# Windowed attention on three 64 by 64 units a block, in one tile shape

### Which function is being tuned?

```python
delta = qpos[:, :, :, None] - kpos[:, :, None, :]     # block of 128 queries, 256 keys
allowed = (delta >= 0) & (delta < WINDOW)             # WINDOW = 128
s = einsum('bnqhgd,bnkhd->bnhgqk', qb, kw) / sqrt(64) - slopes * delta
s = where(allowed, s, NEG_BIG)
p = softmax(concatenate([s, sink], -1))[..., :-1]
a = einsum('bnhgqk,bnkhd->bnqhgd', p, vw)
y_attn = (a * silu(g_attn)) @ w_o_attn
```

### Which lines change?

Of the eight 64 by 64 pieces of a head's 128 by 256 scores, the window leaves out two. The kernel now computes three units of 64 query columns for each key half: the previous tile for the first queries, the current tile for the second queries, and a third unit that has the current tile for one half and the previous tile for the other. The units fill banks 0 and 1 (two each) and half of banks 2 and 3. Every attention product is a 64 by 64 tile. Values and sums share banks 4 and 5, one bank for each query half, and products of different row halves that add to the same columns are kept apart by waits of TensorE on its own signal "rows". Between these waits stand the bias and score products of a later block, where there are any. ScalarE takes three exponentials a block. VectorE's sum over key tiles is gone, and its bias tables are built in the new layout.

```diff
+    def table_units(kh, t, n):
+        return bias_tables[:, kh].rearrange("p t w -> p (t w)")[:, t * 256:(t + n) * 256]
+
...
-            def scores(B):
-                tg, bl = B // 4, B % 4
+            def biased(B):
+
                 if B == 0:
                     e.wait_ge(S("ident"), 1)
                     e.wait_ge(S("bias"), 1)
-                    e.wait_ge(S("biasP"), 6)
+                    e.wait_ge(S("biasP"), 2)
+                for j in range(4):
+                    banks.open(e, ("s", B, j), j, "exp", 3 * B + (j + 1, j + 1, 3, 3)[j])
+                for j in range(4):
+                    r = slice(64 * (j % 2), 64 * (j % 2) + 64)
+                    t, n = ((0 if B > 0 else 1), 2) if j < 2 else ((3 if B > 0 else 4), 1)
+                    for kh in range(2):
+                        e.matmul(bank(j, 0, 256 * n)[64 * kh:64 * kh + 64, :], lhsT=ident[r, r], rhs=table_units(kh, t, n)[r, :],
+                                 start=True, stop=False, tile_position=(r.start, 64 * kh))
+
+            def products(B, units):
+
+                tg, bl = B // 4, B % 4
+                if B == 0:
                     e.wait_ge(S("khalo"), 1)
                 if bl == 0:
                     e.wait_ge(S("q"), 4 * tg + 4)
                     e.wait_ge(S("k"), tg + 1)
-                for kcb in range(2):
-                    t = 1 if kcb == 1 else (2 if B == 0 else 0)
+                for unit in units:
                     for g in range(2):
-                        banks.open(e, ("s", B, kcb, g), 2 * kcb + g, "exp", 4 * B + 2 * kcb + g + 1)
-
-                    for g in range(2):
-                        for r in (0, 64):
-                            o = (r + 64 * g) % 128
-                            e.matmul(bank(2 * kcb + g)[o:o + 64, :], lhsT=ident[r:r + 64, r:r + 64],
-                                     rhs=bias_tables[r:r + 64, t, g * 512:(g + 1) * 512], start=True, stop=False,
-                                     tile_position=(r, o))
-                for kcb in range(2):
-                    kcol = B * 128 + kcb * 128
-                    for g in range(2):
-                        b = 2 * kcb + g
-                        e.matmul(v3(bank(b)), lhsT=kT[g * 64:(g + 1) * 64, kcol:kcol + 128],
-                                 rhs=qT[tg % 2][g * 64:(g + 1) * 64, :, bl * 128:(bl + 1) * 128],
-                                 start=False, stop=True, tile_position=(64 * g, 0)).then_inc(S("bank%d" % b), 1)
-
-            def attend(B):
-                banks.open(e, ("l", B), 5, "lsum", B + 1)
-                if keys_added(B):
-                    for g in range(2):
-                        e.wait_ge(S("expS"), ADDS_AT(B, g))
-                        ins = e.matmul(bank(5)[g * 64:(g + 1) * 64, :], lhsT=ones_bf[:, 0:64], rhs=expS[(ADDS_AT(B, g) - 1) % 3],
-                                       start=True, stop=True, tile_position=(0, 64 * g))
-                else:
-                    for kcb in range(2):
-                        for g in range(2):
-                            e.wait_ge(S("exp"), 4 * B + 2 * kcb + g + 1)
-                            ins = e.matmul(bank(5)[g * 64:(g + 1) * 64, :], lhsT=ones_bf[:, 0:64], rhs=expT[B % 2][g][kcb],
-                                           start=kcb == 0, stop=kcb == 1, tile_position=(0, 64 * g))
-                ins.then_inc(S("bank5"), 1)
-                banks.open(e, ("o", B), 4, "og", B + 1)
+                        b = g if unit < 2 else 2 + g
+                        lo = 256 * (unit if B > 0 else 1 - unit) if unit < 2 else 0
+                        for kh in range(2):
+                            kcol = B * 128 + 64 * kh + (0, 128, 128 * (1 - kh))[unit]
+                            qcol = bl * 128 + (0, 64, 64 * kh)[unit]
+                            ins = e.matmul(v3(bank(b, lo, lo + 256)[64 * kh:64 * kh + 64, :]), lhsT=kT[g * 64:(g + 1) * 64, kcol:kcol + 64],
+                                           rhs=qT[tg % 2][g * 64:(g + 1) * 64, :, qcol:qcol + 64],
+                                           start=False, stop=unit > 0, tile_position=(64 * g, 64 * kh))
+                        if unit > 0:
+                            ins.then_inc(S("bank%d" % b), 1)
+
+            def scores(B):
+                biased(B)
+                products(B, (0, 1, 2))
+
+            def attend(B, first=None, second=None):
+
+                ex = expT[B % 2]
+                own, other = (256, 0) if B == 0 else (0, 256)
+
+                def prev(g, r):
+                    return ex[g][r, own:own + 256]
+
+                def cur(g, r):
+                    return ex[g][r, other:other + 256]
+
+                def mixed(g, r):
+                    return ex[2][r, g * 256:(g + 1) * 256]
+
+                def values(kh, g, block, qh, src, start, stop):
+                    r = slice(64 * kh, 64 * kh + 64)
+                    return e.matmul(bank(4 + qh, 0, 256)[g * 64:(g + 1) * 64, :], lhsT=vtok[r, B + block, g * 64:(g + 1) * 64],
+                                    rhs=src(g, r), start=start, stop=stop, tile_position=(64 * kh, 64 * g))
+
+                def sums(kh, g, qh, src, start, stop):
+                    r = slice(64 * kh, 64 * kh + 64)
+                    return e.matmul(bank(4 + qh, 256, 512)[g * 64:(g + 1) * 64, :], lhsT=ones_bf[r, 0:64],
+                                    rhs=src(g, r), start=start, stop=stop, tile_position=(64 * kh, 64 * g))
+
+                for h in range(2):
+                    banks.open(e, ("a", B, h), 4 + h, "og", B + 1)
                 if B == 0:
                     e.wait_ge(S("khalo"), 2)
                 if B % 4 == 0:
                     e.wait_ge(S("v"), B // 4 + 1)
-                e.wait_ge(S("exp"), 4 * B + 4)
-                for kcb in range(2):
-                    for g in range(2):
-                        ins = e.matmul(bank(4)[g * 64:(g + 1) * 64, :], lhsT=vtok[:, B + kcb, g * 64:(g + 1) * 64],
-                                       rhs=expT[B % 2][g][kcb], start=kcb == 0, stop=kcb == 1, tile_position=(0, 64 * g))
-                ins.then_inc(S("bank4"), 1)
+                e.wait_ge(S("exp"), 3 * B + 3)
+                for g in range(2):
+                    values(0, g, 0, 0, prev, True, False)
+                    values(1, g, 1, 1, cur, True, False)
+                for g in range(2):
+                    values(0, g, 1, 0, mixed, False, False)
+                    ins = values(1, g, 0, 1, mixed, False, False)
+                ins.then_inc(S("rows"), 1)
+                if first is not None:
+                    first()
+                e.wait_ge(S("rows"), 2 * B + 1)
+                for g in range(2):
+                    values(0, g, 1, 1, cur, False, True)
+                    values(1, g, 0, 0, prev, False, True)
+                for g in range(2):
+                    sums(0, g, 1, cur, True, False)
+                    ins = sums(1, g, 0, prev, True, False)
+                ins.then_inc(S("rows"), 1)
+                if second is not None:
+                    second()
+                e.wait_ge(S("rows"), 2 * B + 2)
+                for g in range(2):
+                    sums(0, g, 0, prev, False, False)
+                    sums(1, g, 1, cur, False, False)
+                for g in range(2):
+                    for h in range(2):
+                        ins = sums(h, g, h, mixed, False, True)
+                        if g == 1:
+                            ins.then_inc(S("bank%d" % (4 + h)), 1)
 
...
+            def attend_and_scores(B, n):
+
+                attend(B, lambda: biased(n), lambda: products(n, (0, 1, 2)))
+
             scores(0)
             raw_k(1, 7)
-            attend(0)
-            scores(1)
+            attend_and_scores(0, 1)
             stats_unit(1, 6)
             raw_q(1, 0, 6)
             raw_q(1, 1, 7)
-            attend(1)
-            scores(2)
+            attend_and_scores(1, 2)
             raw_q(1, 2, 6)
             raw_q(1, 3, 7)
-            attend(2)
-            scores(3)
+            attend_and_scores(2, 3)
             stats_unit(2, 6)
             v_unit(1, 7)
-            attend(3)
-            scores(4)
+            attend_and_scores(3, 4)
 
...
             for B in range(4, 16):
                 tg, bl = B // 4, B % 4
@@ -687,34 +741,32 @@
                     scores(B + 1)
                     ga_unit(tg, 2)
                     ga_unit(tg, 3)
-                    attend(B)
+                    attend_and_scores(B, B + 2)
                 elif bl == 1:
-                    scores(B + 1)
                     if n < NTG:
                         k_unit(n)
                         v_unit(n, side())
                     else:
                         for hd in range(4):
                             mem_k(hd)
-                    attend(B)
+                    attend_and_scores(B, B + 2)
                 elif bl == 2:
-                    scores(B + 1)
                     if n < NTG:
                         q_unit(n, 0)
```

(124 more changed lines are left out.)

15 lines of the change are left out of this document (3 added, 12 removed).

### Where does the old version spend its time?

The page is one execution under the profiler, slowest core; times in us unless marked ns, Lnnn a source line. Parts: engine busy times, 40 slices in busy tenths (PEclk is TensorE's granted clock), DMA queues, the critical chain, the costliest instruction groups (busy, mean ns, idle before and its releaser), DMA issues.

```text
span 645.9 us, 11402 instructions; the slowest of 8 cores (643.4 to 645.9 us)
## 1 busy us (share of the span) xinstructions
PE 622.0 (96%) x3719; PEld 290.3 (45%) x3719; DVE 329.2 (51%) x526; ACT 308.2 (48%) x534; POOL 104.4 (16%) x151
## 2 busy tenths in 40 slices
PE   7889999999999999999999999999999999999995
PEld 5434434444445545444444444444444444444442
DVE  6758676675244666554534333334444434444445
ACT  4697878663246667688673222221222221222224
POOL 7010001060002032100002111222122121212210
PEclk9999999999999999999999999999999999999999
DMA  8969606581663744397089902010040000411114
GB/s 244 321 203 142 219 1 101 96 130 42 151 137 87 159 120 96 68 160 141 1 128 154 109 1 81 19 65 33 35 163 33 0 33 34 162 66 66 59 40 162
DMA packets 23543, 65.63 MB, mean 102 GB/s; under 512 B 2624, under 2 KB 12096, under 8 KB 20544
## 3 DMA queue, kind: packets, MB, share of 16 engines
q0 software_dynamic: 8672, 26.74, 22.7%
q1 hardware_dynamic: 14672, 37.91, 20.6%
q10 hardware_dynamic: 144, 0.26, 0.1%
HBM read 71.07 MB, written 10.62 MB: 126 GB/s over the span
## 4 chain that ended last, share of the span: by engine, by line
PE 86%; ACT 5%; DMA 3%; issue 2%; DVE 1%; SPq 1%; ACTq 0%; DVEq 0%
PE psum L351 51%; PE psum L622 13%; PE psum L644 8%; ACT arena L784 4%; DMA arena<-win 3%; PE psum L557 2%; PE psum L461 1%; PE psum L468 1%; ACT L784 1%; PE psum L494 1%; DVE arena L1098 1%; PE psum L592 1%; PE psum L483 1%; PE psum L413 1%; PE psum L605 1%
## 5 line engine op out<-in xcount | busy, mean ns | idle before, releaser
L351 PE MATMUL psum<-arena 128*128 128x512 bf16 x1664 | 383.1, 379 | 4.3 <-ACT arena L784 3.5
L351 PEld LDWEIGHTS psum<-arena 128*128 128x128 bf16 x1664 | 159.9, 98 | 202.6 <-issue 16.2
L784 ACT ACTIVATE arena<-psum 128x512 bf16<-128x512 f32 (+1 forms) x260 | 144.7, 589 | 184.9 <-PE psum L351 166.9
L784 ACT ACTIVATE arena<-arena 128x512 f32<-128x512 f32 (+4 forms) x206 | 124.9, 630 | 121.6 <-DVE arena L1098 90.5
L1098 DVE TENSOR_TENSOR arena<-psum,arena 128x512 f32<-128x512 f32 (+3 forms) x143 | 103.8, 738 | 152.3 <-PE psum L622 57.7
L1098 DVE TENSOR_TENSOR arena<-arena 128x512 bf16<-128x512 f32 (+3 forms) x119 | 78.8, 672 | 51.3 <-ACT arena L784 41.2
L622 PE MATMUL psum<-arena 128*128 128x512 bf16 x384 | 98.5, 379 | 0.0
L1537 POOL TENSOR_TENSOR arena<-arena 128x512 f32<-128x512 f32 (+4 forms) x66 | 59.6, 908 | 135.9 <-DVE arena L1106 132.0
L1106 DVE SCALAR_TENSOR_TENSOR arena<-psum,arena 128x512 f32<-128x512 f32 (+2 forms) x52 | 37.0, 712 | 51.8 <-PE psum L622 43.8
L622 PEld LDWEIGHTS psum<-arena 128*128 128x128 bf16 x384 | 37.6, 98 | 45.3
L644 PE MATMUL psum<-arena 128*128 128x512 bf16 x256 | 57.4, 379 | 0.0
(11 more groups left out here) (73 smaller groups left out, 233.8 us busy)
## 6 DMA issues: line engine op xcount, KB each, us to landing
arena<-win POOLq DMA_DIRECT2D x11, 1024.0 KB, 16.5
arena<-taps SPq DMA_DIRECT2D x32, 271.8 KB, 5.4
arena<-xtok SPq DMA_DIRECT2D x16, 512.0 KB, 5.7
arena<-xm SPq DMA_DIRECT2D x15, 512.0 KB, 15.2
out<-arena POOLq DMA_DIRECT2D x12, 512.0 KB, 3.0
arena<-win SPq DMA_DIRECT2D x8, 512.0 KB, 17.4
arena<-wo POOLq DMA_DIRECT2D x3, 1024.0 KB, 22.1
taps<-arena SPq DMA_DIRECT2D x16, 136.0 KB, 3.3
```

What stands on the lines that cost most here:

```text
L351: ins = e.matmul(bank(b), lhsT=w[:, c, kc, :], rhs=src[:, kc, :], start=kc == 0, stop=kc == KC - 1)
L784: return e.activation(out=out, in_=in_, func=func, **kw)
```

### How long did it take before?

| | |
|---|---|
| time, median of 3 runs (lowest to highest) | 646.83 us (646.55 to 648.35) |
| span of the profiled execution, slowest core | 645.9 us |
| TensorE busy | 622.0 us, 96% of the span, 3719 products |
| VectorE busy | 329.2 us, 51% |
| ScalarE busy | 308.2 us, 48% |
| GpSimd busy | 104.4 us, 16% |
| TensorE on the chain that ended last | 86% of the span |
| mean granted clock, both dies (0 to 3, 4 to 7) | 0.998, 0.997 |

### What was predicted before the run?

The prediction took TensorE, busy 96% of the span, as the bound: 646.8 - 5.9 (pieces) - 1.2 (exponentials) + 4.8 (gate projections) + 1.5 (own-row waits) = 646.0 us, range 641.5 to 650.5.

### What happened to the run time?

Change in run time: +2.2%.

The changed kernel took 663.03 us (median of 6 runs, 660.04 to 773.88) against 647.74 us before. Two of the six runs of each kernel were disturbed; without them the medians are 661.4 and 647.0 us and the ratio is 1.0224, 95% interval 1.0194 to 1.0254, so the change costs about 14.5 us. The forecast was 646.0 us, 641.5 to 650.5.

A forecast was written before the change was run, and what follows sets the result against it.

The forecast's parts named there:

- The pieces save 5.9 us: Sixteen attention blocks on TensorE: 44 products each at 33 ns, 1.58 us a block, 25.3 us instead of about 31.2.
- The forecast's rival: Attention blocks: number of pieces, not columns, sets the pace; 70 ns each, 49.3 us, kernel about 670 us; slower overall: 0.26.
- The gate projection behind blocks 3, 7 and 11 waits 1.6 us for bank 5, 4.8 us in all: First gate projection after these blocks waits for the products' end, about 0.3 us, and two VectorE steps, 1.29 us.
- Six bare waits for TensorE's own rows: Two each in blocks 14 and 15, one each in 6 and 10: about 0.25 us each, 1.5 us added.
- Fewer exponentials shorten two early waits for ScalarE, 1.2 us: Three exponentials a block instead of four shorten two early TensorE waits by about 0.59 us each, 1.2 us gained.
- The list of new waits was complete: The sum's only new waits: gate projections for bank 5, 4.8 us, and TensorE's waits for its own rows, 1.5 us.
- The clock stays full: Unstated assumption: TensorE products priced at paces seen before the change, such as 33 ns; no term for a lower clock.

### Why was the prediction wrong?

The forecast was 646.0 us, a small gain eaten by new waits. The kernel took 663.03 us. The main cause: the attention's small products became as short as forecast, but a block's values and sums now finish together at its end and hold two shared banks until VectorE has taken both, so TensorE waits there and behind the queues that this delays. Its idle time in the attention stretch rose by 14.0 us, from 4.4 to 18.4, where the forecast had 5.1 us of new waits; 3.4 us of low clock came with it, against 5.4 us saved. With sums and values given a bank each and the small pieces kept, 8.2 of the 14.5 us came back; with the sums of squares behind the attention as well, 10.7. The first of these edits also needs one own wait instead of two and puts the next scores behind the block's end, so how much of the 8.2 us is the sharing alone stays open.

- *The pieces save 5.9 us.* Right. Without idle time and low clock, the stretch fell from 102.2 to 96.8 us, 5.4 us; twelve score pieces took 0.35 us, 29 ns each, where the forecast had 33. The forecast's rival, that the number of pieces sets the pace at 70 ns each, would also have ended far slower, but it is not what happened. With these pieces in the order of before, the kernel took 657.46 us: a block then took 2.37 us, because both waits for its own rows are bare. The saving exists only while other products fill those waits.
- *The gate projection behind blocks 3, 7 and 11 waits 1.6 us for bank 5, 4.8 us in all.* Right: 2.04, 1.68 and 1.68 us, 5.4 us. When the projections took other banks, these waits went, and waits of 1.9 us for ScalarE's gates came at the following blocks, with a low clock behind 21 of 24 of them; the kernel gained 3 us.
- *Six bare waits for TensorE's own rows (with nothing between the products that they part), 1.5 us.* Right in place. Their idle time is 0.16 us each, 1.0 us in all; from start to start each costs 0.34 us, 2.0 us in all, so the term was a little small.
- *Fewer exponentials shorten two early waits for ScalarE, 1.2 us.* Wrong, and in sign. The wait at block 0's own products did shrink, from about 1.3 us to 0.2 to 0.9, but the one at the query projection grew. ScalarE works in order, and block 0's inverse stands ahead of block 1's exponentials. The inverse needs the sums, which now come last. ScalarE stood idle 0.54 us before it in the kernel before and 2.04 us in the changed one, as the timelines of the two show (start us, us, operation; idle time and releaser):

```profile
44.25 1.35 ACT L784 ACTIVATE arena<-arena 128x512 f32<-128x512 f32 x2 [0.54 <-DVE arena L1098]
```

```profile
45.25 1.35 ACT L836 ACTIVATE arena<-arena 128x512 f32<-128x512 f32 x2 [2.04 <-DVE arena L1155]
46.51 1.55 ACT L836 ACTIVATE arena<-psum 128x512 bf16<-128x512 f32 x3
47.94 0.70 ACT L836 ACTIVATE arena<-psum,arena 128x512 f32<-128x512 f32 x1
```

  The last line frees the bank of a query projection, and TensorE started that projection at 48.78 after 2.73 us, where it had waited 1.30. Three exponentials took 1.55 us, but they began later.
- *The list of new waits was complete.* This is the step that failed most: 14.0 us of idle time came where the sum had 5.1. The list held the waits at the changed banks and left out the queues behind them: VectorE normalises the next tokens behind its gating step, so the value projection waited 1.3 us; the sums of squares, moved ahead of the attention, stood 0.5 and 0.8 us for banks that VectorE had not yet read; the memory values waited 1.8 us, behind a VectorE product that took 4.71 us beside GpSimd's and not the usual 0.68, so that this wait is not shown to come from the banks; and the blocks that follow the gates 0.95 instead of 0.64 us, three times. With the 1.4 us by which the query projection's wait grew they make 6.7 us (1.3 + 1.3 + 1.8 + 0.9 + 1.4), none of it in the sum; one wait of before, 0.86 us at the memory keys, went. With the sums of squares moved back behind the attention alone, the kernel took 657.12 us, 5.4 us less by the ratios: they then filled most of two gate projections' waits, while their own two waits came back as 1.8 us at the next scores.
- *The clock stays full.* The forecast took every product at the pace of before. Behind waits of 1.6 to 2.7 us the granted clock averaged 0.68 over the next projection, which took 5.30 us instead of 3.63, on some cores and not on others; on average 3.4 us were lost. With dummy products in three of the waits the falls behind these were gone, the stretch shortened by 2.4 us, and the kernel by too little to be told from noise (661.66 us). The clock adds to the loss and is not its main part.

For the last 3.8 us, in the kernel with the banks apart and the squares behind, 12.6 us of idle time against 4.4 before tell where to look, among them 3.2 us at the blocks' first products for ScalarE, 2.6 at the memory values and 2.4 at the query projection; no run took these away one by one.

### What carries over to other kernels?

On an engine that is busy 96% of the span, price a shorter step together with when its result is complete and when its bank comes free; here 5.4 us less work brought 14.0 us of idle time. Follow every in-order queue behind the later result one step further than the bank itself, and place work that needs neither bank right behind it. Two results that are read by different steps were better not put in one bank here: splitting them by result instead of by query half kept the small pieces, saved one wait, and gave back 8.2 of the 14.5 us.

### What did the runs show of the hardware?

Products of 64 by 64 tiles whose key halves add to the same bank were kept one behind the other by a wait, and one such bare wait cost 0.16 us of idle time, 32 of them 5.1 us; from start to start it cost 0.34 us. The Trainium skill, in "TensorEngine Tiling (Array Packing)", section "Gotcha 1: PSUM Pressure", says that different row tiles cannot access one bank at the same time and that software must see to it. The kernel before does not keep to that, and there the measurement decides. Its bias products write one bank from both row halves, into different partitions, with no wait between them. Eight of them, of 512 columns, take 0.56 us (64.14 to 64.70), where projection products of 512 columns take 0.22 us each (16 in 3.56 us): with one row half at a time on each of the two banks they would need 0.89 us, by an estimate from these figures (8 products, two at once). So both halves wrote one bank at the same time. For row halves that add to the same columns of the same partitions every kernel with the small pieces has the wait, so no run shows what would come without it.

VectorE's product of block 12, usually 0.68 us, took 4.71 us while GpSimd ran eight products, as the timelines of the changed kernel's two engines show (start us, us, operation; idle time and releaser):

```profile
148.81 4.71 DVE L1155 TENSOR_TENSOR arena<-arena 128x512 bf16<-128x512 f32 x1 [0.34 <-ACT arena L836]
153.44 0.74 DVE L1171 CAST arena<-psum 128x256 bf16<-128x256 f32 x2
```

```profile
144.85 8.11 POOL L1591 TENSOR_TENSOR arena<-arena 128x512 bf16<-128x512 bf16 x8
```

The copies behind it free the bank for which the memory values waited 1.8 us. The Trainium skill, in "SBUF — State Buffer", section "SBUF: two separate sides", says that VectorE with two inputs from there and GpSimd take one port pair as a lock for a whole instruction. The trace agrees that VectorE stood, and longer than one GpSimd product, which is 1.0 us on average. Beside the same eight products no step of VectorE took over 1.27 us on any core of the kernel before; with the new pieces, in all seven kernels and on every core, one took 2.7 to 4.8 us. No run parted the two engines.
